# Scan stage: two products of group 1, not one, stand beside the states of group 0, and one fewer beside its chunks

## The edit

The steps are the same; only their place in the list changes. `xbc_steps(1)` begins with the products 0 and 1, then taps and conv of product 0, product 2, taps and conv of product 1, and so on.

```diff
     x = xbc_steps(1)
-    n = int(SHARE["x1"])
+    n = 2
     o += [("load", 0), ("load", 1)] + merge(ssd_states(0), x[:n]) + merge(ssd_chunks(0), x[n:])
```

## The computation

```python
def ssd_scan(xs, la, bm, cm, h0, with_output):
    ...
    cs = jnp.cumsum(ac, axis=-1)
    decay_to_end = jnp.exp(cs[..., -1:] - cs)
    states = jnp.einsum('bcsgn,bgrcs,bcsgrp->bcgrpn', bc, decay_to_end, xc)
    ...
    states = jnp.einsum('bgrzc,bcgrpn->bzgrpn', chunk_decay, states)
    ...
    cb = jnp.einsum('bclgn,bcsgn->bgcls', cc, bc)
    scores = cb[:, :, None] * jnp.exp(segsum(ac))
    y_diag = jnp.einsum('bgrcls,bcsgrp->bclgrp', scores, xc)
    y_off = jnp.einsum('bclgn,bcgrpn,bgrcl->bclgrp', cc, states[:, :-1], jnp.exp(cs))
    return (y_diag + y_off).reshape(Bsz, L, G, R, P).astype(xs.dtype), final

def ssd_prepare(xbc_raw, dt_raw, conv_w, conv_b, dt_bias, a_log):
    xbc = jax.nn.silu(dwconv_centred(xbc_raw, conv_w, conv_b))
    ...
```

## Baseline

| what | value |
|---|---|
| time, median of 3 | 2044.58 us |
| profiled execution, its span | 2043.42 us, 2042.1 us |
| TensorE busy | 1960.4 us, 96% |
| VectorE, ScalarE, GpSimd busy | 54%, 45%, 39% |
| 109 to 130 us (states of group 0): TensorE, VectorE, ScalarE busy | 14.13, 11.38, 18.69 of 21 us |
| 130 to 186 us (most of the chunks of group 0): TensorE, VectorE, ScalarE busy | 52.45, 54.65, 34.09 of 56 us |
| granted TensorE clock in both stretches | 1.00 |

### Its profile

The page is one execution under the profiler, slowest core; times in us unless marked ns, Lnnn a source line. Parts: engine busy times, 40 slices in busy tenths (PEclk is TensorE's granted clock), DMA queues, the critical chain, the costliest instruction groups (busy, mean ns, idle before and its releaser), DMA issues.

```text
span 2042.1 us, 28157 instructions
## 1 busy us (share of the span) xinstructions
PE 1960.4 (96%) x11155; PEld 1599.9 (78%) x11155; DVE 1112.5 (54%) x1800; ACT 928.6 (45%) x1841; POOL 800.9 (39%) x447
## 2 busy tenths in 40 slices
PE   6989999989999999999999999999899999999998
PEld 4857787868777777878788888888687777788886
DVE  5577777775575657774544431346755565611114
ACT  3475757574455544223444442344545443532222
POOL 1212222223434215464344444443554550744442
PEclk9999999999999999999999999999899999999999
DMA  7244362523322217765332334345122323433332
GB/s 299 74 159 165 97 193 89 201 96 117 114 58 53 62 42 260 237 218 170 96 95 91 104 98 134 98 126 165 52 63 81 80 58 92 143 103 89 102 103 72
DMA packets 92322, 242.42 MB, mean 119 GB/s; under 512 B 28192, under 2 KB 31392, under 8 KB 90784
## 3 DMA queue, kind: packets, MB, share of 16 engines
q1 hardware_dynamic: 88784, 231.98, 36.0%
q10 hardware_dynamic: 3408, 8.65, 1.1%
HBM read 223.14 MB, written 14.29 MB: 116 GB/s over the span
## 4 chain that ended last, share of the span: by engine, by line
PE 63%; DVE 7%; ACT 2%; POOL 1%; issue 1%; DMA 0%; SPq 0%; ACTq 0%; DVEq 0%; POOLq 0%
PE ps L878 16%; PE ps L880 16%; PE ps L879 16%; PE ps L1246 2%; PE ps L1233 1%; PE ps L1221 1%; PE ps L1309 1%; PE ps L1011 1%; PE ps L1012 1%; PE ps L1013 1%; PE ps L1289 1%; PE ps L1328 1%; PE ps L935 1%; PE ps L936 1%; PE ps L937 1%
## 5 line engine op out<-in xcount | busy, mean ns | idle before, releaser
L2739 POOL TENSOR_TENSOR wlo<-raww,whi 128x1024 fp32r<-128x1024 f32 (+2 forms) x244 | 568.8, 2338 | 877.5 <-ACT whi L1374 866.2
L1374 ACT CAST whi<-raww 128x1024 fp32r<-128x1024 f32 (+2 forms) x279 | 279.2, 1006 | 166.7 <-PE ps L880 152.1
L878 PE MATMUL ps<-hT_h,whi 128*128 128x512 f32 (+1 forms) x688 | 257.5, 374 | 5.5 <-DVE xsc__88 L1935 3.5
L879 PE MATMUL ps<-hT_l,whi 128*128 128x512 f32 (+1 forms) x688 | 250.5, 364 | 0.0
L880 PE MATMUL ps<-hT_h,wlo 128*128 128x512 f32 (+1 forms) x688 | 250.5, 364 | 0.0
L878 PE MATMUL ps<-H_h,whi 128*128 128x512 f32 x480 | 190.8, 397 | 5.9 <-ACT Pf L1409 5.9
L879 PE MATMUL ps<-H_l,whi 128*128 128x512 f32 x480 | 188.0, 392 | 0.0
L880 PE MATMUL ps<-H_h,wlo 128*128 128x512 f32 x480 | 187.9, 392 | 0.0
L878 PEld LDWEIGHTS ps<-hT_h,whi 128*128 128x128 f32 x688 | 130.0, 189 | 30.1 <-issue 4.4
L879 PEld LDWEIGHTS ps<-hT_l,whi 128*128 128x128 f32 x688 | 130.0, 189 | 21.0 <-issue 1.4
L880 PEld LDWEIGHTS ps<-hT_h,wlo 128*128 128x128 f32 x688 | 129.8, 189 | 21.2
(11 more groups left out here) (553 smaller groups left out, 4536.2 us busy)
## 6 DMA issues: line engine op xcount, KB each, us to landing
ec<-csd SPq DMA_DIRECT2D x32, 1024.0 KB, 8.1
raww<-in_w_up SPq DMA_DIRECT2D x44, 512.0 KB, 3.6
modr<-in_w_mod SPq DMA_DIRECT2D x32, 512.0 KB, 5.3
raww<-in_w_xbc SPq DMA_DIRECT2D x24, 512.0 KB, 3.8
raww<-in_w_gl SPq DMA_DIRECT2D x24, 512.0 KB, 3.6
raww<-in_w_z SPq DMA_DIRECT2D x16, 512.0 KB, 3.9
raww<-in_w_g SPq DMA_DIRECT2D x16, 512.0 KB, 3.6
raww<-in_w_os SPq DMA_DIRECT2D x16, 512.0 KB, 4.1
```

Source lines behind the costliest of these rows:

```text
L878: e.matmul(o, whi[:, i, c], hi(k)[:, t0:t1], start=(k == 0), stop=False)
L879: e.matmul(o, whi[:, i, c], lo(k)[:, t0:t1], start=False, stop=False)
L1374: e.copy(o, x.rearrange("p (k c) -> p k c", c=64) if p == plan.first["dt", 0] else x).then_inc(*w_high.mark(("high", p)))
L2739: e.tensor_tensor(o, x, h.bitcast(F32), ALU.subtract).then_inc(*p_wlow.mark(("split", p), ("raw free", p)))
```

## A guess before measuring

TensorE is busy 96% of the whole, but in group 0 ScalarE paces the states and VectorE the chunks. 5.2 + 4.4 - 0.9 = +8.7 us, taken as +8.3: 2052.9 us, 80% range 2047.0 to 2056.5.

## On the chip

The kernel needs nearly the same time, 0.27% more.

The changed kernel took 2048.91 us, the median of 11 runs (2047.17 to 2051.03), against 2044.12 us for the kernel before (11 runs, 2040.58 to 2046.22). The ratio is 1.0027, 95% interval 1.0018 to 1.0035: slower by 3.7 to 7.2 us of 2044, 5.5 us by the ratio; the two medians stand 4.8 us apart. The profiled execution has a span of 2047.5 us, 5.4 us more than before. The instructions are the same 28157 in number, and VectorE was even busy for less time, 1101.4 us and not 1112.5.

What follows compares the result with a forecast made beforehand.

Steps and rivals of the forecast that it cites:

- 5.2 for the states: Group 0's states: with an 8.45 us product between states 5 and 6, they end about 5.2 us later.
- 4.4 for an idle stretch of VectorE: Chunk 0: VectorE, done capping at 133.1, idles 4.4 us until ScalarE's copy for the taps, behind 16 exponentials.
- 0.9 for small waits: Group 0: VectorE gets back about 0.9 us of small waits for products.
- TensorE's time saved in the chunks buys nothing: Group 0's chunks: VectorE sets the pace, so the 8.45 us that TensorE saves there gain nothing.
- in the chunks VectorE's work is the same: Group 0's chunks: VectorE, busy 54.65 of 56 us, has unchanged work, so TensorE's saved 8.45 us bring nothing.
- its strongest rival: Group 0's chunks: splits avoid slow capping pairs, 4 x 2.2 us return, about 2044.6 us; within 0.2% had chance 0.13.
- TensorE has the slack for it: Group 0's chunks: the next product waits for banks the taps free, but TensorE can absorb that; no cost added.

## Looking back

### Why the prediction was right in direction and too large in size

The forecast was 2052.9 us, +8.3, with a range of 2047.0 to 2056.5. The kernel took 2048.91 us against 2044.12, ratio 1.0027 (1.0018 to 1.0035), which is 5.5 us; the medians stand 4.8 us apart. Direction and range held, the forecast size was about half as large again as the measured one. The forecast's own terms add up to +8.7 us: 5.2 for the states, 4.4 for an idle stretch of VectorE, less 0.9 for small waits.

The scan of group 0 has ten states and then four chunks, and beside them TensorE makes the six products of group 1. Each product is followed by its taps: ScalarE copies it out of PSUM, and VectorE adds two passes that read PSUM and free the product's banks. In what follows, "the stretch" is the time from VectorE's copy of the sums ahead of group 0's states to TensorE's turning of B for group 1: 99.65 us before, 106.06 us after.

**The main cause is the product between states 5 and 6 of group 0.** It was worth 4.5 us of the stretch when it was moved alone. TensorE works through its list in order, so the product of 8.45 us holds up state 6. ScalarE, which paces the states with 1.92 us of decays for each, can run ahead by two states only and then stands idle for 4.00 us. With this product alone moved, and everything else at its old place, VectorE's last addition to a state came 5.04 us later, the stretch was 4.52 us longer, and the kernel had a ratio of 1.0020 (1.0011 to 1.0029), 4.1 us. The states were forecast to end 5.2 us later; in the changed kernel it was 5.06.

**That TensorE's time saved in the chunks buys nothing** was right in the main. VectorE sets the pace there: with that product alone moved, the chunks gave back only 0.52 us of those 5.04. The 0.9 us of small waits that the forecast had VectorE get back were 0.92 in the changed kernel.

**VectorE's idle time behind its first pass of the chunks** (it caps the exponents), forecast as 4.4 us, was 4.38: ScalarE's copy for the taps stands behind 16 exponentials of 4.8 us.

**The step that failed is "in the chunks VectorE's work is the same".** The work is the same, the time is not. With every product ScalarE and GpSimd split a weight block into a high and a low part, and a low part on GpSimd beside a pass of VectorE over two SBUF inputs stretches the pair from 2.35 to 4.55 us. Before, four of the five low parts in the chunks fell beside such passes; after, two of four, as some of the split steps moved behind the exponentials. That returned 4.87 us, and so the new order of the chunks, taken alone, cost nothing measurable (ratio 1.0007, interval 0.9998 to 1.0015; in its trace the stretch was 0.48 us shorter). The prediction had this as its strongest rival, with all of 4 x 2.2 us coming back; about half did. That the overlap is the cause was shown by the kernel before with nothing but the splits of three weight blocks moved: the order of VectorE and TensorE stayed, three of the four pairs took 2.35 us, and it was 4.1 us faster than before (ratio 0.9980, 0.9972 to 0.9989).

The Trainium skill, in "SBUF — State Buffer", section "SBUF: two separate sides", states that VectorE and GpSimd share one pair of ports under an exclusive lock, which an operation of VectorE with two SBUF inputs needs against one of GpSimd that reads SBUF, and that whichever starts second blocks until the other is done. The traces agree: a pair over two SBUF inputs took 2.2 us more beside a low part and ended 1.1 us, about one pass, behind it, and the taps, which read one of their inputs from PSUM, took no more than the usual 0.75 us.

**The second failed step is "TensorE has the slack for it"**, said of the wait for the banks that the taps free and that the next product needs. TensorE stood idle for 10.27 us, its granted clock fell from 1.00 to 0.50 (2.4 to 1.2 GHz), and the next product took 10.87 and not 8.45 us. The outputs of chunks 0 and 1 came late, the transfers that bring VectorE's inputs of chunks 2 and 3 wait for them and came late, and VectorE waited 0.69 and 1.98 us. With that idle time filled by 63 small products, the clock stayed at 1.00, the product took 8.44 us, the waits fell to 0.57 us, and the stretch was 1.89 us shorter. So it was the clock, more than the wait itself, that the forecast left out. With 50 small products, which left 2.15 us idle, the clock still fell and the product took 10.04 us. This part arises only where both halves of the change meet: the moved product alone cost 4.52 us, the new order of the chunks alone -0.48, together 6.41.

In "TensorE: Matmul & The Clock Gate", section "Wait — 56ns, not 53.3ns?", the Trainium skill gives 426.7 ns between starts of 512-column products at 1.2 GHz and 215.7 ns at 2.4 GHz. The trace of the changed kernel agrees at the lower clock, 0.43 us behind the idle time, and has 0.23 us later, a little above the Trainium skill's figure; here the measured value counts.

So two errors of opposite sign remained: 4.87 us given back that the sum did not have, against 2.67 us of waits that it did not have either. With them the forecast's 8.7 us become 6.5, and the stretch measured 6.41. The kernel's time has 5.5; the microsecond between is within the scatter of the traces outside the stretch (1.6 us ahead of it, 3.0 behind), and no run shows more of it.

### What to carry to other kernels

Work that fills idle gaps of an in-order engine must fit the gaps: gaps of 0.8 us do not take 8.45 us, however large their sum is, and what stands behind in the list waits for the whole of it. Where moving a step also moves what other engines do at that step, look at what they then run beside; here the place of three weight splits was worth 4.1 us, nearly as much as the whole change. After an idle stretch of some microseconds ask also what the clock does to the next product and who waits for its outputs.

### What the runs showed of the hardware that was not expected

- 50 small bf16 products at a clock of 1.00, followed by 2.15 us of idle time, did not keep the clock: 0.51 in the first 2.5 us after it. A wait of 2.88 us behind a product of 8.45 us, with only the order of the chunks changed, left it at 1.00. In these runs the length of the last gap alone does not tell whether the clock falls.
- The lower clock reached beyond the engine: the product behind the idle time lost 2.4 us, and 1.9 us of that came out at the end of the stretch, by way of the outputs, the transfers that wait for them, and VectorE.
- A low part on GpSimd is itself longer beside a pass of VectorE over two SBUF inputs: 2.83 to 2.85 us before and 3.20 to 3.36 after, against 2.40 us where VectorE makes no such pass meanwhile. Which of the two pays depends on which was first: the low part at 174.29 us in the changed kernel started within a pass, took 3.27 us, and left VectorE's pair at 2.36 us.
